# Remote keys and values by seven block products in place of eight, with the token blocks passed through memory

## The edit

The four heads are taken as two pairs, and a round takes one pair of heads and one pair of remote chunks. The product of two chunks by two heads' weights over two halves of the width is computed as a two by two block product with seven products of sums (`PROD = 7`) in place of eight products. Each product is 4 blocks of the width by 512 columns in three passes as before.

The sums of token blocks are made by POOL in the first part, stored to memory (`rem_d`, 8 blocks of 256 KB for each of seven pairs of chunks), and read back, one block for each product; ACT and DVE split a block into high and low part when it has come back. The high and low parts of the remote tokens that the first part made before are not made. The sums of the weights for a pair of heads lie where the remote tokens lay. They are loaded in blocks of 1 MB; POOL subtracts, ACT makes the high parts, DVE and POOL half of the low parts each. Products of one round add onto one another in PSUM where they can; between them ACT copies three banks to SBUF and DVE adds four blocks (`block_sum`), which ACT and DVE then split as they did before. The own tokens (`hown`) are stored to memory during the middle part and read back at its end, and their place holds the second pair's weights and the weights of the gate. The states of two heads run beside each other, so a state is stored at the end of seven rounds.

The diff, cut to its core:

```diff
+PROD = 7
+HP = H // 2
+ROUNDS = HP * GROUPS
+PRODUCTS = ROUNDS * PROD
+
...
+        def bank_of(m):
+
+            r, i = divmod(m, PROD)
+            return (side2[:, :] if r % 2 else blk[0][:, 0, :], blk[0][:, 1, :], blk[1][:, 0, :], side2[:, :] if r % 2 else blk[0][:, 0, :],
+                    blk[1][:, 0, :], blk[1][:, 1, :], side2[:, :] if r % 2 else blk[0][:, 0, :])[i]
...
+                def load_sum(n):
+
+                    g = W_PLACE[n]
+                    sp.wait_ge(rows_moved[g % 2], 32 * (g // 2 + 1))
+                    sp.wait_ge(rows_full, 2 + g // 2)
+                    h, half = ((0, 0), (0, 1), (1, 0), (1, 1), (1, 1), (0, 1), (1, 0))[n]
+                    sp.dma_start(w_sum_raw(n), w_kv[h, half]).then_inc(ws_loaded[n], 16)
+
+                def load_a(m):
+
+                    g = m // PROD % GROUPS
+                    sp.wait_ge(rows_moved[g % 2], 32 * (g // 2 + 1))
+                    sp.dma_start(a_raw(m), rem_d[g][:, AT_BLOCK[m % PROD], :]).then_inc(a_loaded[m % A_RING], 16)
...
+                for m in range(A_RING):
+                    if m == 6:
+                        spill(STEPS[KV - 1])
+                    sp.wait_ge(w_used, (51, 53, 55, 56)[m // 2])
+                    load_a(m)
+                sp.dma_start(hown_d, hown_both[:, :, :, :].bitcast(F32)).then_inc(hown_moved, 16)
...
+                def token_sums(g):
+
+                    pool.wait_ge(h32_done, 2 * (2 + g // 2))
+                    raw, to = pair_raw(1, g), pair_raw(0, g)
+                    a11, a12, a21, a22 = (raw[:, n * 512:(n + 1) * 512] for n in range(4))
+                    s1, s2, s4, s3 = (to[:, n * 512:(n + 1) * 512] for n in range(4))
+                    nc.gpsimd.tensor_tensor(s1, a21, a22, ALU.add).then_inc(sums_made, 1)
+                    nc.gpsimd.tensor_tensor(s3, a11, a21, ALU.subtract)
+                    pool.wait_ge(sums_made, 3 * g + 1)
+                    nc.gpsimd.tensor_tensor(s2, s1, a11, ALU.subtract).then_inc(sums_made, 1)
+                    pool.wait_ge(sums_made, 3 * g + 2)
+                    nc.gpsimd.tensor_tensor(s4, a12, s2, ALU.subtract).then_inc(sums_made, 1)
+                    pool.wait_ge(sums_made, 3 * g + 3)
+                    if g >= 2:
+                        pool.wait_ge(rows_moved[g % 2], 32 * (g // 2))
+                    for r in range(2):
+                        pool.dma_start(rem_d[g][:, 4 * (1 - r):4 * (2 - r), :].rearrange("p n t -> p (n t)"), pair_raw(r, g)).then_inc(rows_moved[g % 2], 16)
...
+                def w_difference(to, one, other):
+
+                    for n in range(2):
+                        cols = slice(n * UNIT, (n + 1) * UNIT)
+                        last = nc.gpsimd.tensor_tensor(to[:, cols], one[:, cols], other[:, cols], ALU.subtract)
+                    return last
...
+                def store_state(h):
+
+                    pool.wait_ge(s_made, 2 * (h // 2 + 1) * GROUPS - 1 + h % 2)
                     pool.dma_start(state_d[h], state[h % 2]).then_inc(s_stored[h % 2], 16)
-                    if h + 2 < H:
-                        load_state(h + 2)
-
-
-                pool.wait_ge(w_used, STEPS[LAST_KV].units[-1] + 1)
...
+                def token_high(m):
+
+                    act.wait_ge(a_loaded[m % A_RING], 16 * (m // A_RING + 2))
+                    nc.scalar.activation(a_part(0, m), a_raw(m), ACT.Copy).then_inc(token_hi, 1)
+
+                def keep(m, at):
+
+                    act.wait_ge(kv_done, m + 1)
+                    nc.scalar.activation(kept[at], bank_of(m), ACT.Copy).then_inc(copied, 1)
+
+                def block_high(r, b):
+
+                    c, hh = divmod(b, 2)
+                    n = 4 * r + (0, 1, 2, 3)[b]
+                    act.wait_ge(kv_32, n + 1)
+                    nc.scalar.activation(kvhi[b][:, 0:DH], kv32[b][:, 0:DH], ACT.Copy,
+                                         scale=ew[:, 2 * (r % GROUPS) + c, 2 * (r // GROUPS) + hh:2 * (r // GROUPS) + hh + 1])
+                    nc.scalar.activation(kvhi[b][:, DH:2 * DH], kv32[b][:, DH:2 * DH], ACT.Copy).then_inc(kv_hi, 1)
...
+                    if s.i in (LATE, LATE + 1):
+                        pe.wait_ge(kv_32, 4 * ROUNDS - (1 if s.i == LATE else 0))
+                    elif s.i >= 2:
                         pe.wait_ge(*block_read(STEPS[s.i - 2]))
+                    if s.i == LATE:
+                        pe.wait_ge(hown_moved, 32)
                     if s.kind == "kv":
-                        if s.j == 0:
...
+                def own_state(r, hh):
+
+                    n = 2 * r + hh
                     if n == 0:
                         pe.wait_ge(xhat_done, NU)
...
+                def product(m):
+
+                    r, i = divmod(m, PROD)
+                    hp = r // GROUPS
+                    pe.wait_ge(token_lo, KT + m + 1)
+                    if r % GROUPS == 0:
+                        pe.wait_ge(ws_lo, sums_split(hp, i))
+                        pe.wait_ge(ws_lo2, sums_split(hp, i))
+                    if i == 0 and r >= 2:
+                        pe.wait_ge(kv_32, 4 * (r - 1))
+                    if i == 0 and r == 1:
+                        pe.wait_ge(xhat_done, NU)
+                    if i in (1, 2, 5) and r:
+                        pe.wait_ge(kv_32, 4 * (r - 1) + {1: 1, 2: 2, 5: 3}[i])
+                    if i == 2 and r == 0:
+                        pe.wait_ge(*block_read(STEPS[KV - 1]))
+                    if i in (3, 4, 6):
+                        pe.wait_ge(copied, 4 * r + {3: 1, 4: 2, 6: 3}[i])
+                    out = bank_of(m)
+
+                    more = i in (3, 4, 6)
+                    for k in range(4):
+                        for q, (l, r_) in enumerate(PASSES):
+                            last = nc.tensor.matmul(out, a_part(l, m)[:, k * P:(k + 1) * P], w_sum(r_, i)[:, k * 512:(k + 1) * 512],
+                                                    start=(not more and k == 0 and q == 0), stop=(k == 3 and q == 2), skip_group_check=more)
+                    last.then_inc(kv_done, 1)
+
+                def remote():
+
+                    for m in range(PRODUCTS):
+                        r, i = divmod(m, PROD)
+                        product(m)
+                        if r and i in (1, 3):
+                            own_state(r - 1, i // 2)
+                        if i == PROD - 1 and r in GATE_ROUNDS[:2]:
+                            hook("gate_half", GATE_ROUNDS.index(r))
+                        if i == PROD - 1 and r == GATE_ROUNDS[2]:
+                            hook("gate_turn", 0)
 
...
+                def block_sum(r, b):
+
+
+                    dve.wait_ge(copied, 4 * r + (1, 3, 4, 4)[b])
+                    if b == 0:
+                        dve.wait_ge(kv_done, PROD * r + 2)
+                        if r:
+                            dve.wait_ge(own_done, 2 * r - 1)
+                    elif b == 1:
+                        dve.wait_ge(kv_done, PROD * r + 5)
+                        if r:
+                            dve.wait_ge(own_done, 2 * r)
+                    if b == 2:
+                        last = nc.vector.tensor_tensor(kv32[b], kept[0], bank_of(PROD * r + 5), ALU.subtract)
+                    else:
+                        last = nc.vector.tensor_tensor(kv32[b], bank_of(PROD * r + (1, 4, 5, 6)[b]), kept[(0, 0, 0, 1)[b]], ALU.add)
+                    last.then_inc(kv_32, 1)
+
+                def block_low(r, b):
+
+                    c, hh = divmod(b, 2)
+                    h = 2 * (r // GROUPS) + hh
+                    dve.wait_ge(kv_hi, 4 * r + b + 1)
+                    nc.vector.scalar_tensor_tensor(out=kvlo[b][:, 0:DH], in0=kv32[b][:, 0:DH], scalar=ew[:, 2 * (r % GROUPS) + c, h:h + 1],
+                                                   in1=kvhi[b][:, 0:DH].bitcast(F32), op0=ALU.mult, op1=ALU.subtract)
+                    nc.vector.tensor_tensor(kvlo[b][:, DH:2 * DH], kv32[b][:, DH:2 * DH], kvhi[b][:, DH:2 * DH].bitcast(F32),
+                                            ALU.subtract).then_inc(kv_lo, 1)
...
```

More of the change, by code:

```diff
@@ L331, in build @@
         w_loaded = [sem(f"w_loaded{s}") for s in range(RING)]
-        m_loaded = [sem(f"m_loaded{n}") for n in range(MOD_UNITS)]
+        block_loaded = [sem(f"block_loaded{n}") for n in range(MOD_UNITS)]
         m_used = sem("m_used")
@@ L440, in build @@
                 MODULATED_AT[at + half].append((n, half))
[L441 to L445, removed]
+            if n == 0:
+                HIGH_AT[at + 2].append((n, -1))
+                LOW_AT[at + 3].append(-1)
+            gates_at = at + 3 if n else at + 4
             GATES_AT[gates_at].append(n)
@@ new lines, in _ @@
+                for m in range(A_RING, PRODUCTS):
+                    if m == A_RING + 8:
+                        sp.wait_ge(hown_moved, 16)
+                        for n, (h, half) in enumerate(((2, 0), (3, 0), (3, 1))):
```

(123 more changed lines are left out.)

399 lines of the change are left out of this document (228 added, 171 removed).

## The computation

```
h = rmsnorm(x, norm_g) * (1 + scale[:, None]) + shift[:, None]
q, k, v, o, z_a, g_if, u, v_b, z_b, g_a, g_b = split_cols(h @ w_in)
# for each head, chunk and direction:
C_loc = einsum('bhcs,bhcsv,bhcsk->bhcvk', e, v, k)     # e: weight of a token by its gates
n_loc = einsum('bhcs,bhcsk->bhck', e, k)
C_new = sp * C + sl * C_loc                            # scan over the chunks
```

## Baseline

| what | before |
|---|---|
| time, median of 3 runs | 828.75 us (828.41 to 829.19) |
| profiled execution, span of the slowest core (1) | 829.7 us |
| spans of the 8 cores in it | 823.8 to 829.7 us |
| PE busy | 805.2 us (97%) |
| PEld busy | 724.1 us (87%) |
| DVE busy | 404.1 us (49%) |
| ACT busy | 289.2 us (35%) |
| POOL busy | 80.6 us (10%) |
| share of PE in the chain that ended last | 93% |
| remote products (L971), first to last start | 237.9 to 587.1 us |

### One profiled run, no edit

How to read it: one execution, slowest core, us unless ns; L and a number is a source line. 1 busy time by engine, 2 the same in 40 slices (tenths; PEclk the granted TensorE clock), 3 DMA queues, 4 the chain that set the end, 5 groups by cost and what they waited for, 6 DMA issues and landing times.

```text
span 829.7 us, 13400 instructions; the slowest of 8 cores (823.8 to 829.7 us)
## 1 busy us (share of the span) xinstructions
PE 805.2 (97%) x5128; PEld 724.1 (87%) x5128; DVE 404.1 (49%) x679; ACT 289.2 (35%) x424; POOL 80.6 (10%) x74
## 2 busy tenths in 40 slices
PE   3999999999999999999999999999999999999996
PEld 1689999999998888888888888887999899999995
DVE  1656668967532214312423233313353775777653
ACT  1256768585531112111311121111325334443242
POOL 0017533300000000000000000000011000000002
PEclk9998899999999999999999999999999999999887
DMA  8999768555750003100310024200467353334951
GB/s 273 339 294 279 226 198 238 170 168 170 208 177 1 1 1 102 51 1 1 103 50 1 1 78 147 106 0 4 130 212 234 111 192 113 104 119 137 222 164 55
DMA packets 29886, 107.40 MB, mean 129 GB/s; under 512 B 3544, under 2 KB 3800, under 8 KB 28544
## 3 DMA queue, kind: packets, MB, share of 16 engines
q1 hardware_dynamic: 26208, 90.44, 35.8%
q0 software_dynamic: 3328, 14.85, 5.6%
q10 hardware_dynamic: 288, 1.26, 0.6%
HBM read 97.22 MB, written 9.32 MB: 128 GB/s over the span
## 4 chain that ended last, share of the span: by engine, by line
PE 93%; DMA 2%; DVE 2%; issue 1%; ACT 1%; POOL 0%; DVEq 0%; SPq 0%; ACTq 0%; POOLq 0%
PE blk L971 37%; PE blk L1018 29%; PE blk L987 8%; PE side L1106 5%; PE side L1145 1%; DMA mod_a<-w_mod 1%; PE side L927 1%; PE blk L940 1%; DMA wlo_raw<-w_units 1%; PE side L1141 1%; PE side L1078 1%; PE blk L953 1%; PE side L1123 1%; PE side L1031 1%; PE side L1055 1%
## 5 line engine op out<-in xcount | busy, mean ns | idle before, releaser
L971 PE MATMUL blk<-whi,hrem 128*128 128x512 f32 x896 | 283.1, 392 | 0.0
L971 PEld LDWEIGHTS blk<-whi,hrem 128*128 128x128 f32 x896 | 168.3, 188 | 37.7 <-issue 1.7
L1364 DVE TENSOR_TENSOR wlo<-wlo_raw,whi 128x1024 fp32r<-128x1024 f32 x111 | 141.8, 1297 | 75.5 <-ACT whi L696 73.0
L971 PE MATMUL blk<-wlo,hrem 128*128 128x512 f32 x448 | 174.9, 390 | 0.0
L1018 PE MATMUL blk<-hown,whi 128*128 128x272 f32 (+1 forms) x800 | 165.3, 303 | 0.0
L1018 PEld LDWEIGHTS blk<-hown,whi 128*128 128x128 f32 x800 | 133.7, 197 | 0.0
L1452 DVE SCALAR_TENSOR_TENSOR kslot<-blk,ew,kslot 128x256 fp32r<-128x256 f32 x56 | 27.0, 483 | 217.6 <-ACT vslot L746 217.6
L696 ACT ACTIVATE whi<-wlo_raw 128x1024 fp32r<-128x1024 f32 x111 | 114.8, 1052 | 51.4 <-DMA wlo_raw<-w_units 51.3
L1018 PE MATMUL blk<-hown,wlo 128*128 128x272 f32 (+1 forms) x400 | 123.4, 309 | 0.0
L744 ACT ACTIVATE kslot<-blk,ew 128x256 fp32r<-128x256 f32 x56 | 26.6, 475 | 261.5 <-PE blk L971 246.3
L971 PEld LDWEIGHTS blk<-wlo,hrem 128*128 128x128 f32 x448 | 84.2, 188 | 17.2
(11 more groups left out here) (305 smaller groups left out, 1074.3 us busy)
## 6 DMA issues: line engine op xcount, KB each, us to landing
wlo_raw<-w_units SPq DMA_DIRECT2D x111, 512.0 KB, 4.3
hrem_raw<-x_rem SPq DMA_DIRECT2D x14, 512.0 KB, 6.0
mod_a<-w_mod SPq DMA_DIRECT2D x12, 512.0 KB, 15.2
own_d<-stage SPq DMA_DIRECT2D x20, 272.0 KB, 4.7
wlo_end_raw<-w_units SPq DMA_DIRECT2D x9, 512.0 KB, 4.3
hrem_raw<-w_gate SPq DMA_DIRECT2D x4, 1024.0 KB, 7.4
run_state<-state POOLq DMA_DIRECT2D x4, 514.0 KB, 5.9
state_d<-run_state POOLq DMA_DIRECT2D x4, 514.0 KB, 4.3
```

The source lines that it names most:

```text
L971: last = nc.tensor.matmul(b[:, c, :], hrem[l][:, 2 * s.g + c, K, :], w_part(r, n)[:, k * 512:(k + 1) * 512], start=(K == 0 and q == 0), st ...
L1364: nc.vector.tensor_tensor(w_part(1, n), w_raw(n), w_part(0, n).bitcast(F32), ALU.subtract).then_inc(w_split, 1)
```

## Timing with the edit

New time over old: 1.0875, so slower.

The kernel became slower: 902.6 us (median of 4 runs, 900.3 to 906.3) against 828.9 us on the same chip, a ratio of 1.0875 with a 95% interval of 1.0848 to 1.0903. In some executions of any kernel here the granted clock of some cores is lower and the time is longer; the ratios, and the times given for the experiments, leave those out.

A forecast was written before the change was run, and what follows sets the result against it. PE alone was taken to set the pace in the middle part; 38 us saved there, less 16 us at junctions (7, 4 and 5), made 22 us less: 807 us, range 795 to 821.

The forecast's parts named there:

- the price of that preparation, 7 us: First part and start of the rounds: making and storing sums and replacing them by weights before the middle part costs 7 us.
- the 2 us for 1024 columns: POOL's pace, assumed for the last groups it handles in series before the middle part: about 2 us for 1024 columns.
- The saving of 38 us: Middle part: seven products in place of eight leave 168 fewer, at 0.23 us each, taking 38 us off the path.
- DVE and ACT stayed hidden: Each round of seven: DVE and ACT gain 14 and 10 us of work, hidden beside about 22 us of PE.
- The strongest way named against the prediction: PE waits 3 to 4 us in each of 14 rounds for a block's drain, and 10 at junctions: about 841 us.
- POOL's wait for a finished state: Start of the second pair of heads: POOL waits for a finished state before splitting the last weight sum, 4 us.
- The end, priced at 5 us: At the end PE waits for the last block sums, splits and first late weights, hidden before: 5 us.

## Afterwards

### Why the prediction was wrong

The prediction was 807 us, faster by 22; measured were 902.6 us against 828.9.

**The main cause: 71.5 us ahead of the remote products.** The first remote product starts at 309.4 us in place of 237.9. With the whole preparation left out (token sums, their stores, the differences of the first pair's weights) it started at 237.8 us again, and the ratio to the kernel before fell from 1.0875 to 1.0118. Of the 71.5 us, 57.9 are waits of PE, which had none in that part before, and 13.7 are slower work: the granted clock of PE was lower around the waits, at a mean of 0.79 over the part in place of 0.95.

**The failing step was the price of that preparation, 7 us.** It was judged by the bytes, by the mean share of the DMA engines (0.62 in a stretch before) and by POOL's pace. What it left out is that the work is a chain through queues in program order. POOL waits for loads of weights, 68.3 us in four waits; behind the first, of 19.2 us, stand the norm's next root and tree, and PE, also in order, stops for them for 10.0 and 14.2 us. Later loads of weights may start only when token sums have been stored; SP's queue waits for the stores with the loads of the next projection's weights behind, and PE stops for 17.5 us. The transfers on this chain are slow besides. The load behind the 19.2 us took 14.7 us to land, and in the 17.5 us wait a load of a unit of weights landed about 20 us after its issue. The mean share of the DMA engines, 0.76 over the part, shows neither the full stretches (0.96 between 250 and 290 us) nor the empty ones (0.00 between 194.7 and 201.0 us). The Trainium skill ("DMA: Bandwidth & Descriptors", section "Issuing engines are not separate DMA queues") says that transfers started by any engine share the same 16 DMA engines. The trace agrees: beside POOL's stores and the loads of 1 MB the loads of weight units landed in a median of 7.4 us between 100 and 240 us, in place of 4.3.

The price also took POOL to be faster than it was: the 2 us for 1024 columns came from a group that mixes 1024, 512 and 256 columns, and the operations of 1024 columns alone took 2.6 us in the kernel before.

**Neither POOL's waits nor the stores alone explain it.** With the stores cut to an eighth the products started at 293.2 us. With only POOL's order changed, its trees ahead of the first difference of weights, they started at 292.6; with POOL's differences of weights and its waits for their loads left out, at 277.9. With those left out and the trees ahead they started at 277.9 again, since stores of 14 to 15 us and the loads behind them then held PE up. With the differences out, the trees ahead and seven eighths of the stores gone they started at 253.8 us: 55.6 us earlier, 8 more than the 31.5 and 16.2 of the two alone, so each hid a small part of the other. These figures hold to some 4 us: a run that left this part as it was started at 305.5 us. How the stores' share divides between their bytes and SP's wait for them was not settled. Nor was how the last 16 us come about, which stay with POOL's token sums, the small rest of the stores and the loads that wait for it.

**The saving of 38 us was 34 at most, and was given back.** Seven products undisturbed take 22.45 us with the state's products, and the two steps of the kernel before that they replace took 24.9: 2.4 us less in a round and 34 in fourteen. The few us short of 38 come from the pace: in such rounds a product starts every 0.233 us, before it was every 0.229. DVE and ACT stayed hidden in such rounds, as forecast. The strongest way named against the prediction, a stall in every round, did not occur; its 841 us also do not follow from its terms, which give 843 to 857. But the remote products took 347.1 us where fourteen undisturbed rounds take 314.3. Of the difference, 16.0 us went at the start of the second pair of heads, where 4 had been forecast. Besides POOL's wait for a finished state, which was named, VectorE's splits took 2.5 to 2.7 us in place of 0.41 to 0.68 while POOL subtracted weights. With those subtractions left out that round took 29.4 us in place of 38.5. Another 8.3 us went in one round that took 30.8 us. Its loads of token blocks stood in SP's queue behind a load of the gate's weights that waited for a gate product, and PE stood still for 4.6 us; the gate's own products and a lower clock behind the wait (a mean of 0.94 over the round) make up the rest. That reading is from the trace alone. The last 8.5 us are spread over other rounds, with gate products, which the kernel before had too, and short waits. This is why even without all preparation the kernel was not faster than before.

**The end, priced at 5 us, cost nothing on balance:** the late part took 242.2 us against 242.4.

### What to carry to other kernels

When a change moves work to a nearly idle engine, do not add busy times; write that engine's queue in its order, mark every wait, and ask what stands behind each wait that another engine needs soon. The same holds for the queue that issues loads: a load that waits for a store holds up every load after it in that queue. A mean share of the DMA engines does not price a load: ask how many transfers are under way when it is issued. A saving on the engine at the limit, here 34 us, is soon lost when what that engine needs is ready later, here by 71.5 us.

### What the runs showed of the hardware

VectorE and GpSimd lengthen each other's operations. While GpSimd subtracted from SBUF to SBUF almost without a pause, VectorE's operations with both inputs in SBUF took 2.49 to 2.66 us in place of 0.41 to 0.68, whether of 256 or 512 columns, and one with an input in PSUM took 0.69 as ever. GpSimd's sums of 512 columns took 2.24 to 2.25 us beside VectorE's splits in place of 1.26 to 1.30. The Trainium skill ("SBUF — State Buffer", section "SBUF: two separate sides") describes this as an exclusive lock: one of the two gets the shared pair of ports for a whole instruction and the other blocks. The trace agrees, each short operation of VectorE taking about as long as one of GpSimd's, whose 1024 columns took 2.5 to 2.7 us there.

A wait of PE can cost more than its length. After the 14.2 us wait the granted clock was 0.50, the level of 1.2 GHz, and then 1.00 again, 2.4 GHz. The rows give the stretch, its length in us, the busy time of PE, PEld, DVE, ACT and POOL with their instructions, the granted clock, the share of the DMA engines and GB/s; PE was busy throughout both, with 29 products in the first and 50 in the second:

```profile
194.70:201.00 6.30, 6.30 (x29) 6.30 (x30) 3.10 (x3) 0.00 (x0) 2.71 (x2) 0.50 0.00 0
202.00:208.00 6.00, 6.00 (x50) 6.00 (x49) 2.10 (x3) 3.00 (x5) 0.00 (x0) 1.00 0.61 169
```

Not every fall needs a wait: in the kernel before, where PE was busy in all of the 40 us from 180 to 220 us, the mean granted clock was 0.94.
